# Folding a decayed-state addition in a chunked RWKV-7 scan from TensorE identity matmuls into VectorE fused operations

**Profile.** The page is one execution under the profiler, slowest core; times in us unless marked ns, Lnnn a source line. Parts: engine busy times, 40 slices in busy tenths (PEclk is TensorE's granted clock), DMA queues, the critical chain, the costliest instruction groups (busy, mean ns, idle before and its releaser), DMA issues. The chain is left out here.

```text
span 2846.4 us, 56240 instructions
## 1 busy us (share of the span) xinstructions
PE 2600.0 (91%) x23158; PEld 2401.5 (84%) x23158; DVE 1451.6 (51%) x2359; ACT 1041.0 (37%) x1681; POOL 319.4 (11%) x308
## 2 busy tenths in 40 slices
PE   5999999899679888999979999989996789899998
PEld 4889999888578878999968898988885788789997
DVE  3333466545666655443443345655365766554434
ACT  3333244344523324433253323443353233243323
POOL 0000121000022213000100002300000322040001
PEclk7999999998789998999989999999997899989999
DMA  8766433232100012446466663432221000234463
GB/s 275 238 213 205 149 105 111 83 92 63 60 13 3 3 43 75 133 126 195 128 211 215 226 187 113 121 96 75 83 75 45 3 3 4 68 93 126 126 207 105
DMA packets 482184, 319.92 MB, mean 112 GB/s; under 512 B 15474, under 2 KB 438920, under 8 KB 481800
## 3 DMA queue, kind: packets, MB, share of 16 engines
q1 hardware_dynamic: 481928, 316.32, 36.6%
HBM read 311.30 MB, written 4.98 MB: 111 GB/s over the span
## 5 line engine op out<-in xcount | busy, mean ns | idle before, releaser
L826 PE MATMUL acc<-xm_hi,w_hi 128*128 128x384 f32 x2512 | 873.0, 348 | 52.4 <-DVE xm_lo L1914 33.1
L828 PE MATMUL acc<-xm_hi,w_lo 128*128 128x384 f32 x2512 | 854.8, 340 | 0.0
L827 PE MATMUL acc<-xm_lo,w_hi 128*128 128x384 f32 x2448 | 832.8, 340 | 0.0
L1904 DVE TENSOR_TENSOR w_lo<-raw,w_hi 128x1024 fp32r<-128x1024 f32 (+1 forms) x420 | 519.9, 1238 | 493.4 <-ACT w_hi L1435 485.8
L826 PEld LDWEIGHTS acc<-xm_hi,w_hi 128*128 128x128 f32 x2512 | 484.1, 193 | 96.3 <-issue 57.6
L1435 ACT ACTIVATE w_hi<-raw 128x1024 fp32r<-128x1024 f32 (+1 forms) x420 | 438.7, 1045 | 302.3 <-PE acc L828 219.5
L828 PEld LDWEIGHTS acc<-xm_hi,w_lo 128*128 128x128 f32 x2512 | 483.4, 192 | 0.0
L827 PEld LDWEIGHTS acc<-xm_lo,w_hi 128*128 128x128 f32 x2448 | 471.0, 192 | 1.5
L826 PE MATMUL acc<-h_hi,w_hi 128*128 128x384 f32 x704 | 243.0, 345 | 8.5 <-DVE w_lo L1904 8.5
L827 PE MATMUL acc<-h_lo,w_hi 128*128 128x384 f32 x704 | 240.2, 341 | 0.0
L828 PE MATMUL acc<-h_hi,w_lo 128*128 128x384 f32 x704 | 240.1, 341 | 0.0
(11 more groups left out here) (345 smaller groups left out, 3347.3 us busy)
## 6 DMA issues: line engine op xcount, KB each, us to landing
raw<-in_ffn_w_in SPq DMA_DIRECT2D x179, 512.0 KB, 3.9
modw<-in_w_mod SPq DMA_DIRECT2D x71, 1024.0 KB, 6.1
raw<-in_w_in SPq DMA_DIRECT2D x114, 512.0 KB, 4.2
raw<-in_ffn_w_out SPq DMA_DIRECT2D x64, 512.0 KB, 4.8
raw<-in_ffn_w_out SPq DMA_DIRECT2D x32, 384.0 KB, 3.5
raw<-in_w_up SPq DMA_DIRECT2D x24, 512.0 KB, 3.5
modx<-in_w_mod SPq DMA_DIRECT2D x9, 1024.0 KB, 12.8
raw<-in_w_out SPq DMA_DIRECT2D x16, 512.0 KB, 4.2
```

What stands on the lines that cost most here:

```text
L826: pe.matmul(out, lhs[0], rhs[0], start=first, stop=False)
L827: pe.matmul(out, lhs[0], rhs[1], start=False, stop=False)
L828: return pe.matmul(out, lhs[1], rhs[0], start=False, stop=last)
L1904: done(dve.tensor_tensor(w_lo[:, c % SPL, 0:w], raw[:, c % RAW, 0:w], w_hi[:, c % SPL, 0:w].bitcast(F32), ALU.subtract), lo_done)
```

**Timings so far.**

- median of 3 runs: 2844.82 us (2844.54 to 2848.76)
- the profiled execution: 2848.76 us, its span in the trace 2846.4 us
- PE (TensorE matmul) busy: 2600.0 us, 91%
- DVE (VectorE) busy: 1451.6 us, 51%
- ACT (ScalarE) busy: 1041.0 us, 37%
- POOL (GpSimd) busy: 319.4 us, 11%
- granted TensorE clock, mean: 0.939 of full

**Reference program.**

```python
def _rwkv_scan(S0, r, w, kk, a, k, v, reverse):
    def step(S, inp):
        r_t, w_t, kk_t, a_t, k_t, v_t = inp
        sa = jnp.einsum('bhvk,bhk->bhv', S, -kk_t)
        S = S * w_t[:, :, None, :] + sa[..., None] * (kk_t * a_t)[:, :, None, :] + v_t[..., None] * k_t[:, :, None, :]
        return S, jnp.einsum('bhvk,bhk->bhv', S, r_t)
    xs = tuple(jnp.moveaxis(t, 1, 0) for t in (r, w, kk, a, k, v))
    S, out = lax.scan(step, S0, xs, reverse=reverse)
    return S, jnp.moveaxis(out, 0, 1)
```

**Change tried.** In the state update, the decay-scaled old state no longer enters the new state's PSUM bank as a matmul with the identity (`id64`). Instead VectorE computes `spg = sp * gg` (two 128x64 operations) before each of the first three `sas` copies, and the scaling of the new state becomes `new * gg + spg` in one `scalar_tensor_tensor` for each chain. The scalings that took two chains in one 128x128 operation with a broadcast factor become one 128x64 operation per chain with the factor as a per-partition scalar; only the last operation of such a group signals and is waited for. The final state of the context chains, `spo`, becomes an addition followed by two scalings.

```diff
--- before.py
+++ after.py
@@ -375,6 +375,7 @@
                 rn = sb("rn", [128, NCH, 2 * NB], ctx=ph)
                 gnr = sb("gnr", [128, NCH, 2], ctx=ph)
                 sp = sb("sp", [128, 4, CH], ctx=ph)
+                spg = sb("spg", [128, 2, CH], ctx=ph)
                 spo = sb("spo", [128, 2, CH], ctx=ph)
                 sld = sb("sld", [128, 2, NB, CH], ctx=ph)
                 ksq = (cs, zi, zx, osum)
@@ -1291,9 +1292,6 @@
                         if i < NSTEP - 1:
                             for s, d, q in chains:
                                 quads(slot(sn_bank(i), s), ktok[:, NQ * d + q, :], vtok[:, j, q, :], s == 0, False)
-                            for s, d, q in chains:
-                                if s < 2 or i >= 1:
-                                    quads(slot(sn_bank(i), s), id64, sp[:, s, :], False, False)
                         for s, d, q in chains:
                             quads(slot(pb[3], q), vtok[:, j, q, :], gr[:, NQ * d + q, 2, :], i == 0 and s == 0, False)
                         pe.wait_ge(r_ready, n + 1)
@@ -2278,36 +2276,43 @@
                         mine = xt[:, u, :].rearrange("p q s -> p (q s)")
                         done(dve.tensor_tensor(mine, mine, pb[d][:, 0:TOK], ALU.add), xt_ready)
 
-                    def scaled_states(out, new, by):
-
-                        return dve.tensor_tensor(out, new.rearrange("p (s v) -> p s v", s=2),
-                                                 by.rearrange("p (s o) -> p s o", o=1).to_broadcast([128, 2, CH]), ALU.mult)
-
-                    def chain_factors(t, j, at):
-
-                        flat = t[:, j % 2, :, :].rearrange("p d q -> p (d q)")
-                        return flat[:, at[0]:NQ + at[1] + 1:NQ + at[1] - at[0]]
-
                     def scan_start(j):
 
                         dve.wait_ge(state_t, j + 1)
-                        done(scaled_states(sp[:, 0:2, :], pb[2][:, 0:2 * CH], chain_factors(eh, j, (2, NQ - 1))), sp_ready)
+                        for s, d, q in scan_chains(0)[0:2]:
+                            ins = dve.tensor_scalar(sp[:, s, :], pb[2][:, d * CH:(d + 1) * CH],
+                                                    eh[:, j % 2, d, q:q + 1], None, ALU.mult)
+                        done(ins, sp_ready)
 
                     def scan_solve(j, i):
 
                         w = len(scan_chains(i)) * CH
+                        if i < NSTEP - 1:
+                            for s, d, q in scan_chains(i)[0:2]:
+                                link(dve.tensor_scalar(spg[:, s, :], sp[:, s, :], gg[:, j % 2, d, q - d:q - d + 1], None, ALU.mult))
                         dve.wait_ge(sa_done, NSTEP * j + i + 1)
                         done(dve.tensor_copy(sas[:, :, :].rearrange("p s v -> p (s v)")[:, 0:w], pb[1][:, 0:w]), sas_ready)
 
                     def scan_state(j, i):
 
-                        bank = (pb[2], acc[0])[i % 2]
                         dve.wait_ge(sn_done, (NSTEP - 1) * j + i + 1)
-                        done(scaled_states(sp[:, 0:2, :], bank[:, 0:2 * CH], chain_factors(gg, j, (2 + i, NQ - 2 - i))), sp_ready)
+                        for s, d, q in scan_chains(i):
+                            new, by = (pb[2], acc[0])[i % 2][:, s * CH:(s + 1) * CH], gg[:, j % 2, d, q - d:q - d + 1]
+                            if s < 2:
+                                ins = dve.scalar_tensor_tensor(out=sp[:, s, :], in0=new, scalar=by, in1=spg[:, s, :],
+                                                               op0=ALU.mult, op1=ALU.add)
+                                if s == 1:
+                                    done(ins, sp_ready)
+                            elif i == 0:
+                                ins = dve.tensor_scalar(sp[:, s, :], new, by, None, ALU.mult)
                         if i == 0:
-                            done(scaled_states(sp[:, 2:4, :], bank[:, 2 * CH:4 * CH], chain_factors(gg, j, (0, 0))), sp_ready)
+                            done(ins, sp_ready)
                         if i == 1:
-                            done(scaled_states(spo[:, :, :], bank[:, 2 * CH:4 * CH], chain_factors(eh, j, (1, 0))), spo_ready)
+                            link(dve.tensor_tensor(spo[:, :, :].rearrange("p d v -> p (d v)"), acc[0][:, 2 * CH:4 * CH],
+                                                   sp[:, 2:4, :].rearrange("p s v -> p (s v)"), ALU.add))
+                            for s, d, q in scan_chains(1)[2:4]:
+                                ins = dve.tensor_scalar(spo[:, d, :], spo[:, d, :], eh[:, j % 2, d, q:q + 1], None, ALU.mult)
+                            done(ins, spo_ready)
 
                     def scan_out(j):
```

**Outcome.** The kernel now needs 0.83% more time.

The changed kernel took 2869.97 us (median of 4 runs, 2867.02 to 2873.01), against 2844.81 us for the kernel before on the same occasion. The ratio is 1.0083, with a 95% interval of 1.007 to 1.0094: 25 us slower.

The account below looks back on a forecast made before the run. Both engines were taken as nearly full, with VectorE setting the end of steps 1 and 2. About +2.2 us in six scans and +0.8 in two made 15 us, cut by a third to +10: 2855 us, range 2846 to 2861.

Parts of the forecast that it names:

- that it gets slower: Whole kernel: slower by 0.36%, at a chance of 0.75, with 0.18 for within 0.2% and 0.07 for faster.
- the first reason: In steps 1 and 2 of a scan VectorE sets the end, so removing TensorE's identity matmuls there gives nothing back.
- only step 0 to give its 0.23 us back: Of 0.93 us of TensorE matmuls removed per scan, only step 0, where VectorE waits, returns its 0.23 us.
- the size of the added work: About +2.2 us in each of six scans with preparation and +0.8 in the two last: 15 us.
- +0.9 in step 1: Step 1: two spg (0.5 us) and four scalings for two (1.1 for 0.6), less 0.1 of slack.
- +1.2 in step 2: Step 2: fused operations (+0.3), spo operations (+0.5) and two spg (+0.5), given as +1.2 us.
- +0.3 in step 3: Step 3 of a scan waits 0.3 us longer for the state.
- +0.8 in each of the two scans without preparation: The two last scans, which carry no preparation, each grow by about 0.8 us.
- three terms for step 2: Step 2: two fused for one (+0.3 us), three spo operations for one (+0.5), two spg (+0.5).
- a 128x64 scaling out of PSUM was put at 0.22 us: VectorE: 128x64 put at about 0.22 us, from copies of 0.29 us at 128x128 and 0.42 at 128x256.
- the cut by a third to +10 us: VectorE operations with no wait between them may overlap their fixed part, taken to cancel a third of 15 us: +10 us.

**Why the prediction was wrong.**

**The main cause.** A scan has four steps, 0 to 3, and each turns on VectorE's copy into `sas`, which TensorE waits for. The change put work on VectorE where VectorE's list already ended last, and took work from TensorE mostly where TensorE did not. In the six scans in which VectorE also prepares the next tile, the `sas` copy of steps 1 and 2 starts as soon as VectorE has done its preparation for the next tile. The change lengthened that list, and the eight scans grew by 21.6 us in the trace, from 123.21 to 144.84 us. The added operations themselves account for 13.0 us of this, a stall behind GpSimd for 5.6 and TensorE's lower clock inside the scans for 3.0: the 5.6 us came back in step 2 when its two added operations were moved out of GpSimd's way, the 3.0 when TensorE's waits were filled, and 13.0 is the rest. Leaving the two spg operations per step out brought the kernel from 1.0083 to 1.0035 of the time before. What then remains in the scans, 5.1 us, goes with the narrower operations that replace 128x128 ones, net of what TensorE saves.

**Right: that it gets slower, and the first reason.** The prediction was 2855 us with 2846 to 2861 as the range. The measured 2869.97 us is above it. It expected VectorE to bound steps 1 and 2 and only step 0 to give its 0.23 us back. Taking the identity matmuls alone out of the kernel before shortened the eight scans by 3.4 us in the trace, not by the 7.5 us of matmul time removed. Step 0 got 0.19 us shorter in the changed kernel.

**Nearly right: the size of the added work, before it was cut.** The sum from the rows of the kernel before was +0.9 in step 1, +1.2 in step 2 and +0.3 in step 3, less 0.2 in step 0, and +0.8 in each of the two scans without preparation, 15 us in all. (Its three terms for step 2 add up to 1.3.) Measured were +0.88 in step 1, and in step 2, once nothing stalled, +1.22 in the second scan (4.84 for 3.62 us). Step 3 at full clock was +0.17, and the scans without preparation +0.5. The added work by itself came to 13.0 us. In part this is luck, since two misses cancel: a 128x64 scaling out of PSUM was put at 0.22 us and takes 0.28, and two of them overlap a little:

```profile
L2307 DVE TENSOR_SCALAR sp<-pb,gg x16: 274/280/284, 862.4 to 2454.0; 128x64 f32<-128x64 f32 x16
L2302 DVE SCALAR_TENSOR_TENSOR sp<-pb,gg,spg x32: 274/280/285, 861.9 to 2461.1; 128x64 f32<-128x64 f32 x32
L2314 DVE TENSOR_SCALAR spo<-spo,eh x16: 247/252/256, 868.0 to 2458.6; 128x64 f32<-128x64 f32 x16
```

A pair of the first takes 0.48 us, of the second 0.47, of the third 0.42.

**Wrong: the cut by a third to +10 us.** It took operations without a wait between them to overlap their fixed part, and took a third off all the added work for it. They do overlap, but each pair gains only 0.08 to 0.09 us against two single ones, and there are at most two such pairs in a step. The two spg operations of a step, more than half of the added time, are linked one by one and cannot overlap: 0.54 us for two of 0.254. The measured 13.0 us in place of 10 would still have given 2858 us, inside the range. What carried the time out of it are the two terms that follow.

**Wrong: a missing term, the stall behind GpSimd, 5.6 us.** An spg operation takes 0.254 us, but in step 2 both stood in the list right where GpSimd starts two operations of 1.0 us each, the first of them 0.13 us behind the end of VectorE's own `kt` operation. The pair then took 1.16 us in the first scan of a layer and 1.62 in the second and third, for 0.54 elsewhere. Putting the pair ahead of the preparation, with no other change, brought every spg operation back to at most 0.257 us and the step from 5.93 to 4.84 us. The Trainium skill, on its page "SBUF — State Buffer", section "Who interferes with whom", says that a VectorE `tensor_scalar` between SBUF tiles can take the port pair that it shares with GpSimd, and that the second to issue blocks fully until the first is done. The trace agrees: the stalled operations ended 0.05 us after GpSimd's. The profile before already had the sign. In the first scan a VectorE operation on 128x5 elements took 0.87 us:

```profile
869.81 0.87 DVE L2233 TENSOR_TENSOR gg<-eh 128x5 f32<-128x5 f32 x1
```

while GpSimd had started this:

```profile
869.66 1.00 POOL L1866 TENSOR_TENSOR aa<-aa,kk 128x384 f32<-128x384 f32 x1
```

The same instruction took 0.17 us at its shortest elsewhere. The operation ended at 870.68 and GpSimd's at 870.66. The same section of the page names operations with two SBUF inputs, like this one, beside those of `tensor_scalar`.

**Wrong: a missing term, TensorE's clock.** The prediction let TensorE wait, and priced the wait once. The granted clock was 0.86 to 0.91 in the six scans with preparation, for 1.00 before, and 0.62 in the 5.7 us behind that wait. With those waits filled by useless matmuls the clock was 1.00 there, step 3 lost its excess, and the kernel took 1.0048 of the time before instead of 1.0083: 10 us less, though TensorE did more. In the traces 3.0 us of it are in the scans and 5.6 between them. The page "TensorE: Matmul & The Clock Gate" of the Trainium skill, section "What's actually happening", describes such a gate, which sets the clock by how busy TensorE has been; the trace agrees, with 0.62 behind the wait and 1.00 with the waits filled. The stalls and the clock overlap: without the stall, TensorE waits less, and the clock in the second and third scan of the first layer was 1.00 even without filling, though 0.92 to 0.94 in the other four with preparation.

Between the scans the clock cost less than these 10 us suggest. The kernel before also had a low clock there, behind a wait of 2.49 us for VectorE, in five of the six stretches between scans. The change moved the low clock forward into the scan and its end. Up to the end of that wait the six stretches grew by 12.4 us (by 0.7 with the waits in the scans filled), behind it they shrank by 8.1, and 4.3 us of loss are left. That the second part got shorter is luck for the changed kernel. With the waits filled the six took 242.53 us, 1.4 less than in the kernel before, so about that much of the 10 us is not the change's cost undone.

**What stays open.** The stretches between the scans do the same work and vary by several us from one kernel to the next: 243.91 us before, 248.17 changed, 251.29 with spg moved ahead, 242.70 without identity matmuls. They go with the clock: the first and second stretch of a layer took 40.0 to 40.6 us where it was 1.00 throughout, 41.5 to 42.2 at 0.96, and up to 43.3 at 0.92 to 0.95 with spg moved ahead. The changed kernel's took 42.2 to 43.1 at 0.96 to 0.98, since TensorE enters them late. Each is one execution, and where the low clock falls from one to the next is not shown. The rest of the program was 7.9 us shorter in the changed kernel's profiled execution, which no run explains. The narrower operations were not put back alone, and the kernel before was not run with its own waits filled.

**What to carry to other kernels.**

When work moves from one engine to another, find at each handover which of the two ends last, and count the added operations there at their full duration, less only the overlap that rows of such pairs show. Then look at what a third engine does at the very moment where a new operation will stand: a small instruction in the profile that is several times its usual length is the sign of a stall that the new operation may meet as well. A wait handed to TensorE can cost again in its clock, in the stretch behind it too, so a stretch at 1.00 should be checked before it is given more idle time. The mean clock of a long stretch hides this; cut it at the waits.

**What the runs showed of the hardware.**

- A VectorE `tensor_scalar` on 128x64 float32 between SBUF tiles took 0.254 us alone and up to 1.035 us while GpSimd ran a 1.0 us `tensor_tensor`. A VectorE copy from PSUM beside the same GpSimd operation kept its 0.29 us.
- Two 128x64 scalings out of PSUM with no wait between them took 0.48 us, 0.28 each with an overlap of 0.08, where one 128x128 operation with a broadcast factor took 0.29 us. Two fused 128x64 operations took 0.47 us.
- Added, useless matmuls in TensorE's waits made the kernel about 10 us faster (ratio to the kernel before 1.0048, 1.0031 to 1.0065, instead of 1.0083, 1.007 to 1.0094).
- The granted clock was 0.62 in the 5.7 us behind a wait of TensorE of 2.66 us, and 1.00 in the whole scan with that wait filled. In the kernel before, a clock below 1.00 followed a wait of 2.49 us in five of six cases.
